# Lower expert row of each token fetched and joined in the expert stage; final norm of tiles 1, 3 and 5 on ScalarE and GpSimd

### Which function is being tuned?

```python
top_v, top_i = lax.top_k(logits, TOP_K)                # TOP_K = 2 of 8 experts
gates = jax.nn.softmax(top_v, axis=-1)
...
y = lax.ragged_dot(jax.nn.silu(a) * b, w2, sizes)      # each token at its experts
y = y * gates.reshape(-1)[order][:, None].astype(y.dtype)
out = jax.ops.segment_sum(y, tok, num_segments=n)
return x + out.reshape(B, T, D)
...
y = _rmsnorm(x, p['final_norm'])                       # x * rsqrt(mean(x*x) + eps) * g
```

### What does the change do?

In the last job of the expert stage, GpSimd loads the residual rows of tiles 0 to 7 into memory that is free by then, and, once the job's up products are done, gathers each token's row with the lower slot number, five tiles at a time. VectorE multiplies each by its gate and adds it to the residual (`join`), one tile for each down tile. The final stage gathers only the row with the higher slot number (both for tile 8). Routing sorts slots and gates by slot number. For tiles 1, 3 and 5 ScalarE multiplies by the norm's factor and GpSimd by the gain. The final tiles live in the joined rows, without a ring of three buffers. ScalarE starts the final stage with a square root on one element.

```diff
+EARLY = NT - 1
+EARLY_ROWS = 5
+BY_POOL = (1, 3, 5)
...
+                dve.tensor_tensor(slots[:, 0, :], slotf[:, 0, :], slotf[:, 1, :], ALU.min)
+                v(dve.tensor_tensor(slots[:, 1, :], slotf[:, 0, :], slotf[:, 1, :], ALU.max))
...
                     copy_down(j, i, u)
+                    if join and 2 * i + u:
+                        join(2 * i + u - 1)
...
+            if join:
+                join(EARLY - 1)
...
                 def leave_last():
+                    sp.wait_ge(joined, EARLY)
                     sp.wait_ge(yr_copied, PRE + YFILLS * NE)
...
+                def early_frames():
+                    for t in range(EARLY):
+                        pool.dma_start(r["frames"](t), m["h_dram"][t * P:(t + 1) * P, :]).then_inc(frames_loaded, 16)
+                def early_outputs(joins):
+                    for t in range(EARLY):
+                        if t >= EARLY_ROWS:
+                            pool.wait_ge(joined, joins + t - EARLY_ROWS + 1)
+                        pool.indirect_dma_start(out=early_rows[:, t % EARLY_ROWS, :], out_offset=None, in_=m["y_dram"],
+                                                in_offset=bass.IndirectOffsetOnAxis(ap=r["slot"][:, 0, t:t + 1], axis=0)).then_inc(early_gathered[t % EARLY_ROWS], 16)
...
                     if j < NE - 1:
                         gather(j + 1)
+                    else:
+                        pool.wait_ge(x_turned, PRE + KD * NE)
+                        early_frames()
                     if j:
                         leave(j - 1)
+                    if j == NE - 1:
+                        for u in range(2):
+                            pool.wait_ge(tile_done[u], PRE + NP * j + NF)
+                        early_outputs(0)
...
+                def join(t, nth=0):
+                    i = t % EARLY_ROWS
+                    if t == 0:
+                        dve.wait_ge(frames_loaded, 16 * EARLY * (nth + 1))
+                    dve.wait_ge(early_gathered[i], 16 * (early_of(i) * nth + t // EARLY_ROWS + 1))
+                    dve.scalar_tensor_tensor(out=r["frames"](t), in0=early_rows[:, i, :], scalar=r["gate"][:, 0, t:t + 1], in1=r["frames"](t),
+                                             op0=ALU.mult, op1=ALU.add).then_inc(joined, 1)
...
 def final_stage(nc, m, io, r):
                 for t, (s, n) in enumerate(TILES):
-                    for a in range(TOP_K):
-                        pool.indirect_dma_start(out=y[0:n, t, a, :], out_offset=None, in_=m["y_dram"],
-                                                in_offset=bass.IndirectOffsetOnAxis(ap=r["slot"][0:n, a, t:t + 1], axis=0)).then_inc(gathered[t], 16)
+                    pool.indirect_dma_start(out=y[0:n, t, :], out_offset=None, in_=m["y_dram"],
+                                            in_offset=bass.IndirectOffsetOnAxis(ap=r["slot"][0:n, 1, t:t + 1], axis=0)).then_inc(gathered[t], 16)
...
+                for nth, t in enumerate(BY_POOL):
+                    pool.wait_ge(scaled, PRE + nth + 1)
+                    pool.tensor_tensor(x(t), x(t), gain[:, :], ALU.mult).then_inc(pool_ready, 1)
...
-                    sp.dma_start(xh[0:n, t, :], m["h_dram"][s:s + n, :]).then_inc(x_loaded[t], 16)
...
+                def scale(t):
+                    act.wait_ge(factor_ready, PRE + BY_POOL.index(t) + 1)
+                    act.activation(x(t), x(t), ACT.Copy, scale=rinv[:, t:t + 1]).then_inc(scaled, 1)
+
+                act.activation(warm[:, :], m["eps"][:, :], ACT.Sqrt)
...
+                    if t - 1 in BY_POOL:
+                        scale(t - 1)
...
-                    if t >= 3:
-                        dve.wait_ge(stored[t % 3], PRE + 16 * (t // 3))
-                    xo = x[0:n, t % 3, :]
-                    v(dve.scalar_tensor_tensor(out=xo, in0=y[0:n, t, 0, :], scalar=r["gate"][0:n, 0, t:t + 1], in1=xh[0:n, t, :], op0=ALU.mult, op1=ALU.add))
-                    dve.scalar_tensor_tensor(out=xo, in0=y[0:n, t, 1, :], scalar=r["gate"][0:n, 1, t:t + 1], in1=xo, op0=ALU.mult, op1=ALU.add).then_inc(mixed, 1)
+                    dve.wait_ge(gathered[t], 16)
+                    dve.scalar_tensor_tensor(out=x(t)[0:n, :], in0=y[0:n, t, :], scalar=r["gate"][0:n, 1, t:t + 1], in1=x(t)[0:n, :], op0=ALU.mult, op1=ALU.add).then_inc(mixed, 1)
```

More of the change, by code:

```diff
@@ L2211, in _ @@
                 sp.wait_ge(zero_set, PRE + 1)
-                for i in range(KF // 2):
-                    sp.dma_start(m["y_dram"][i * ZERO_ROWS + MAIN:(i + 1) * ZERO_ROWS + MAIN, :].rearrange("(a p) c -> p a c", a=2),
+                for i in range(ZERO_PIECES):
+                    at = i * ZERO_ROWS + MAIN - RANK_CAPS[-1]
+                    sp.dma_start(m["y_dram"][at:at + ZERO_ROWS, :].rearrange("(a p) c -> p a c", a=2),
                                  zeros[:, :, :].broadcast_to([ZERO_ROWS // 2, 2, D])).then_inc(tail_zeroed, 16)
-                sp.wait_ge(tail_zeroed, PRE + 16 * (KF // 2))
+                sp.wait_ge(tail_zeroed, PRE + 16 * (ZERO_PIECES))
             @block.tensor
@@ L2400 @@
 ZERO_ROWS = 224
+ZERO_PIECES = -(-(SLOTS - MAIN + RANK_CAPS[-1]) // ZERO_ROWS)
 def job_tiles(cap):
@@ L2422, in route_stage @@
         chosen = [st.sb(f"chosen{i}", [P, NT, n]) for i, (c, n) in enumerate(job_tiles(FIRST_CAP))]
-        first_slot, idsf = st.sb("first_slot", [P, NT]), st.sb("idsf", [P, NT])
+        idsf = st.sb("idsf", [P, NT])
         first_ids = r["first_ids"]
@@ L2430, in route_stage @@
         at_rank, square = st.sb("at_rank", [P, NE, NE]), st.sb("square", [P, NE, NE])
-        slotf = st.sb("slotf", [P, TOP_K, NT])
+        slotf, slots, order, share = (st.sb(n, [P, TOP_K, NT]) for n in ("slotf", "slots", "order", "share"))
         jobsf = st.sb("jobsf", [P, JOBS + 1])
@@ L2601, in _ @@
                 v(dve.tensor_reduce(slotf[:, 1, :], two[:, :, :], AX.X, ALU.add))
-                v(dve.tensor_tensor(first_slot[:, :], slotf[:, 0, :], slotf[:, 1, :], ALU.min))
+                dve.tensor_tensor(slots[:, 0, :], slotf[:, 0, :], slotf[:, 1, :], ALU.min)
+                v(dve.tensor_tensor(slots[:, 1, :], slotf[:, 0, :], slotf[:, 1, :], ALU.max))
                 dve.wait_ge(numbers_l, PRE + 16)
@@ L2605, in _ @@
                     dve.tensor_tensor(chosen[i][:, :, :], numbers[:, c:c + n].unsqueeze(1).broadcast_to([P, NT, n]),
-                                      first_slot[:, :].unsqueeze(2).broadcast_to([P, NT, n]), ALU.is_equal).then_inc(chosen_ready, 1)
-                dve.tensor_copy(r["slot"][:, :, :], slotf[:, :, :]).then_inc(slots_ready, 1)
+                                      slots[:, 0, :].unsqueeze(2).broadcast_to([P, NT, n]), ALU.is_equal).then_inc(chosen_ready, 1)
+                dve.tensor_copy(r["slot"][:, :, :], slots[:, :, :]).then_inc(slots_ready, 1)
+                dve.tensor_tensor(order[:, 0, :], slotf[:, 0, :], slotf[:, 1, :], ALU.is_le)
+                v(dve.tensor_tensor(order[:, 1, :], slotf[:, 0, :], slotf[:, 1, :], ALU.is_gt))
                 v(dve.tensor_tensor(square[:, :, :], at_rank[:, :, :].rearrange("p e r -> p r e"), by_col(index), ALU.mult))
@@ L2620, in _ @@
                 v(dve.reciprocal(m1[:, :], m1[:, :]))
-                v(dve.tensor_tensor(r["gate"][:, 0, :], m1[:, :], rtok[:, :], ALU.mult))
-                dve.tensor_tensor(r["gate"][:, 1, :], r["gate"][:, 0, :], e21[:, :], ALU.mult)
+                dve.tensor_tensor(m1[:, :], m1[:, :], rtok[:, :], ALU.mult)
+                v(dve.tensor_tensor(share[:, :, :], order[:, :, :], e21[:, :].unsqueeze(1).broadcast_to([P, TOP_K, NT]), ALU.mult))
+                dve.tensor_tensor(slotf[:, 0, :], order[:, 0, :], share[:, 1, :], ALU.add)
+                v(dve.tensor_tensor(slotf[:, 1, :], order[:, 1, :], share[:, 0, :], ALU.add))
+                dve.tensor_tensor(r["gate"][:, :, :], slotf[:, :, :], m1[:, :].unsqueeze(1).broadcast_to([P, TOP_K, NT]), ALU.mult)
                 dve.tensor_tensor(r["mean_scale"][:, :], root[:, :], root[:, :], ALU.mult).then_inc(root_set, 1)
@@ L2650, in expert_stage @@
         by_gain = lambda k: m["gains"][:, G_FFN1 + k:G_FFN1 + k + 1]
+        early_rows = hx[:, :, :, :].rearrange("p a k c -> p (a k c)").rearrange("p (i c) -> p i c", c=D)
         raw = st.sb("raw", [P, 2, 2, KH, P])
@@ L2662, in expert_stage @@
         y_stored, last_stored = st.sem("y_stored", pre=False), st.sem("last_stored")
+        frames_loaded, joined = st.sem("frames_loaded", pre=False), st.sem("joined", pre=False)
+        early_gathered = [st.sem(f"early_gathered{i}", pre=False) for i in range(EARLY_ROWS)]
+        early_of = lambda i: len(range(i, EARLY, EARLY_ROWS))
         x_bank = lambda k, cap: (pa, pb)[k // 2 % 2][:, k % 2, 0:cap]
@@ L2666, in expert_stage, with jobs @@
         tile_done = w_used[1]
-        def jobs(eng, job):
+        def jobs(eng, job, again=None):
             n_jobs = eng.value_load(r["jobs"][0:1, JOBS:JOBS + 1], min_val=NE, max_val=JOBS)
@@ L2676, in jobs, with in_turn @@
                         job(j)
```

(85 more changed lines are left out.)

### What does the profiler show before the change?

The page is one execution under the profiler, slowest core; times in us unless marked ns, Lnnn a source line. Parts: engine busy times, 40 slices in busy tenths (PEclk is TensorE's granted clock), DMA queues, the critical chain, the costliest instruction groups (busy, mean ns, idle before and its releaser), DMA issues. The chain is left out here.

```text
span 4431.6 us, 86070 instructions
## 1 busy us (share of the span) xinstructions
PE 4140.9 (93%) x34147; PEld 3960.9 (89%) x34147; DVE 2275.8 (51%) x3004; ACT 1734.1 (39%) x3045; POOL 994.0 (22%) x774
## 2 busy tenths in 40 slices
PE   7999998998988999899888889999999999999993
PEld 6999997887978999899875778999999999999993
DVE  5666665765445444432436544444454544545554
ACT  5863332555213222321115325434343434444442
POOL 2434212433434444333311222000000000000001
PEclk9999999999999999999989989999999999999996
DMA  3223687565411222442212126556566666666675
GB/s 92 79 84 93 172 225 201 140 169 163 130 58 59 69 88 75 129 129 77 58 36 72 41 78 157 160 156 173 162 173 172 180 177 184 181 180 193 181 208 202
DMA packets 976529, 593.22 MB, mean 134 GB/s; under 512 B 114961, under 2 KB 934770, under 8 KB 976290
## 3 DMA queue, kind: packets, MB, share of 16 engines
q1 hardware_dynamic: 907392, 533.53, 42.7%
q10 hardware_dynamic: 60162, 30.09, 2.6%
q0 software_dynamic: 8736, 26.26, 1.8%
HBM read 493.67 MB, written 95.72 MB: 133 GB/s over the span
## 5 line engine op out<-in xcount | busy, mean ns | idle before, releaser
L2909 DVE TENSOR_TENSOR experts_w<-experts_raw,experts_w 128x1024 fp32r<-128x1024 f32 x352 | 415.5, 1221 | 143.1 <-ACT experts_w L2873 143.1
L210 PE MATMUL experts_pa<-experts_hx,experts_w 128*128 128x264 f32 (+6 forms) x1408 | 411.5, 292 | 2.9 <-DVE experts_w L2909 2.9
L210 PE MATMUL experts_pd<-experts_hid,experts_w 128*128 128x264 f32 (+6 forms) x1408 | 410.0, 291 | 0.0
L212 PE MATMUL experts_pa<-experts_hx,experts_w 128*128 128x264 f32 (+6 forms) x1408 | 408.8, 290 | 0.0
L210 PE MATMUL experts_pb<-experts_hx,experts_w 128*128 128x264 f32 (+6 forms) x1408 | 408.7, 290 | 0.0
L211 PE MATMUL experts_pa<-experts_hx,experts_w 128*128 128x264 f32 (+6 forms) x1408 | 408.5, 290 | 0.0
L211 PE MATMUL experts_pd<-experts_hid,experts_w 128*128 128x264 f32 (+6 forms) x1408 | 408.4, 290 | 0.0
L212 PE MATMUL experts_pd<-experts_hid,experts_w 128*128 128x264 f32 (+6 forms) x1408 | 408.1, 290 | 0.0
L212 PE MATMUL experts_pb<-experts_hx,experts_w 128*128 128x264 f32 (+6 forms) x1408 | 408.0, 290 | 0.0
L211 PE MATMUL experts_pb<-experts_hx,experts_w 128*128 128x264 f32 (+6 forms) x1408 | 407.6, 289 | 0.0
L210 PE MATMUL ffnup_pm<-ffnup_x_hi,ffnup_w 128*128 128x272 f32 x1232 | 361.4, 293 | 32.8 <-DVE ffnup_x_lo L1688 20.7
(11 more groups left out here) (461 smaller groups left out, 11171.4 us busy)
## 6 DMA issues: line engine op xcount, KB each, us to landing
experts_raw<-in_moe_w SPq DMA_DIRECT2D x352, 512.0 KB, 4.8
experts_raw<-in_moe_w SPq DMA_DIRECT2D x128, 704.0 KB, 5.9
projected<-proj_out SPq DMA_DIRECT2D x48, 544.0 KB, 3.8
proj_w<-in_gdn_w_in ACTq DMA_DIRECT2D x48, 512.0 KB, 4.0
ffnup_raw<-in_ffn_w SPq DMA_DIRECT2D x44, 512.0 KB, 4.8
ffndown_w<-in_ffn_w SPq DMA_DIRECT2D x32, 704.0 KB, 4.6
mixout_w<-in_gdn_w_out SPq DMA_DIRECT2D x32, 512.0 KB, 3.7
ffndown_raw<-hidden SPq DMA_DIRECT2D x44, 272.0 KB, 4.1
```

The source lines that it names most:

```text
L210: pe.matmul(out, as_r(w_hi), as_r(x_hi), start=first, stop=False, skip_group_check=resumed)
L212: return pe.matmul(out, as_r(w_lo), as_r(x_hi), start=False, stop=last, skip_group_check=resumed)
L2909: dve.tensor_tensor(as_r(w[:, u, 1, x, 0:KD, :]), raw[:, x, u, 0:KD, :], w[:, u, 0, x, 0:KD, :], ALU.subtract).then_inc(split[x][u], 1)
```

### What were the times without the change?

| | us |
|---|---|
| median of three runs (4424.2 to 4433.28) | 4430.34 |
| the profiled execution | 4433.12 |
| its span | 4431.6 |
| TensorE matmul busy in the span | 4140.9 |
| VectorE busy | 2275.8 |
| ScalarE busy | 1734.1 |
| GpSimd busy | 994.0 |
| gathers, queue q0, of 16 DMA engines' span | 1.8% |
| last stage: first instruction to end of the span | 4366.43 to 4431.6 |

### Faster or slower?

The edit saved 0.51% of the run time.

The kernel takes 4406.8 us (median of five runs, 4405.62 to 4411.66) for 4430.34 us before: a ratio of 0.9949, 95% interval 0.9936 to 0.9963, which is 23.5 us less. The profiled execution took 4405.62 us, with a span of 4403.8 us.

What follows compares the result with a forecast made beforehand. Taken to bound the kernel: TensorE, always busy in the last down products, then the final stage as a bare tail. 4373 + 23.5 + 2 + 3.6 = 4402, with 3 us of stall 4404 us, range 4396 to 4417.

Steps and rivals of the forecast that it cites:

- The joins cost nothing on the way because VectorE is half idle in the last down products: Last down products: eight joins of 1.28 us fit VectorE's idle half, read as busy 54 of 106 us.
- The way to end slower: Eight down tiles: bursts starve weight loads, TensorE stalls some 5 us in each, 40 us against 29, at 4441; slower 0.02.
- A burst of residual loads stalls TensorE for 3 us: Last down products: a 4 MB burst takes 14 us at 284 GB/s, weight loads lag, 3 us of stall taken.
- The first mix starts 5 us behind the first gather's issue: Final stage: first mix some 5 us after the first issue, near 4373, for 16.6 us before.
- The sum: Final stage's end: 4373 + 23.5 + 2 + 3.6 = 4402 for 4431.6, before the stall allowance.
- 16.6 us before: Final stage before the change: first gather issued at 4367.2, first mix said to start only at 4383.7.
- VectorE has 16 x 1.28 = 20.5 us of large work, 3 us of small and 2 us of ring: Final stage: 9 mixes, one extra for tile 8 and 6 scalings, about 3 us small operations, 2 us added.
- 2 us of ring: Final stage: 2 us added because ScalarE, with about 18.5 us of work, is in a dependent ring with VectorE.
- 3.6 us from the last scaling to the end: End of the final stage: last scaling ends at 4428.0, 3.6 us before the end of the span; kept in the sum.
- the 29 of the forecast: Final stage: a gain of about 29 us, 4402 for 4431.6, before 3 us of stall.
- forecast gain of 26 us: Whole kernel: net gain 26 us, to 4404, after 3 us of stall is taken from about 29 us.

### Why was the prediction right on the time, and which steps missed?

The main cause of the 23.5 us is the last stage, which nothing else overlaps: it shrank from 65.2 to 41.5 us, 23.6 us less. VectorE sets its length: from the first mix on it has 27 large operations of 1.28 us before and 16 after, and its waits of 8.1 us for stores are gone. Step by step the length was (from the third line on, the kernels also have the sorted slots and the smaller edits of the change):

| last stage | us |
|---|---|
| before | 65.2 |
| no ring of three buffers | 58.0 |
| residual rows fetched in the last expert job, no ring | 49.4 |
| lower expert row fetched and joined there as well | 38.3 |
| tiles 1, 3, 5 scaled by ScalarE and GpSimd as well (the change) | 41.5 |

Point by point:

- *The joins cost nothing on the way because VectorE is half idle in the last down products.* Right, though the stretch that was read for it (VectorE busy 54 of 106 us) is nearly half up products. In the down products alone VectorE was busy 23.0 of 59 us before and 32.7 after, the DMA engines 0.54 and 0.76, and TensorE 59.0 of 59.0 us in both. From the first job's first turning of rows to the last stage the two kernels took 1436.1 and 1436.0 us.
- *The way to end slower: bursts starve the weight loads, a join waits for its gather ahead of a weight split, and TensorE stalls 5 us in each of eight down tiles.* It did not happen: in those 59 us ScalarE waited 3.6 us for weights, no join waited for its gather, and TensorE had no gap.
- *A burst of residual loads stalls TensorE for 3 us.* There was no stall: in the 22 us around the burst the DMA engines went from 0.45 to 0.96 busy and from 125 to 308 GB/s, and TensorE stayed busy in all 22 us. A loss of 2.5 us stands somewhere else, in the first of the eight jobs (expert stage 1695.1 us for 1692.6). Sorting the two slots of each token slows the weight loads that run beside the scatters of the token numbers. Sorted slots alone, put into the kernel before, raised TensorE's wait for weights there from 2.9 to 5.6 us, lengthened the expert stage by 2.8 us and brought the time to 1.0013 (1.0004 to 1.0023) of before. In the changed kernel with all scaling on VectorE, going back to unsorted slots for the scatters took that wait from 8.9 to 2.9 us and the expert stage from 1698.8 to 1693.3 us. That 3 us allowed and 2.5 us lost are nearly equal is luck.
- *The first mix starts 5 us behind the first gather's issue.* It took 7.1 us. The sum itself used 4373, which is 5.8 us behind the issue, so it was 1.3 us short. The comparison with 16.6 us before was misread: the chain of waits enters tile 1's mix at 4383.8, whereas tile 0's ran at 4378.7, 11.5 us after the first issue. The chain shows the piece that was waited for last, not the first of its kind. The sum was built forward from the issue, so the misreading did not enter it.
- *VectorE has 16 x 1.28 = 20.5 us of large work, 3 us of small and 2 us of ring.* This step failed: 30.2 us for 25.5. The 16 operations took 26.7 us, since three ran beside a GpSimd multiply and took 3.36 us, 3 x 2.08 = 6.2 us more; the 5 us for small operations and ring were 3.5. With all nine tiles scaled by VectorE there are 19 large operations, all of 1.28 us, and this stretch takes 27.1 us. So in the last stage giving three scalings away cost 3.2 us, where 3 x 1.28 = 3.8 us were to be saved; 6.2 - 3.8 = 2.4 us of it are accounted for, the rest is not placed. In a kernel with all scaling on VectorE and three GpSimd multiplies on spare data, run once, one VectorE operation took 7.19 us and the stage 5.9 us more. The whole times do not show the 3.2 us: with all scaling on VectorE the kernel took 4413.4 us, more than the 4406.8 of the change, by what it lost ahead of the last stage; with the scatters by unsorted slots as well it took 4406.8 us. The Trainium skill, page "SBUF — State Buffer", section "Who interferes with whom", says that a VectorE instruction with two inputs in SBUF contends with a GpSimd instruction that reads SBUF, that the port pair they share is an exclusive lock, and that the order of issue decides which of them blocks. The changed kernel's trace agrees: the long operations read two tiles in SBUF, start 0.4 to 0.5 us behind a multiply, and end 1.1 us behind the multiply's end, which is most of an operation's 1.28 us. With the spare multiplies the wait is the same, but the order of the records is not: there the held operation's record begins 0.5 us ahead of the first multiply's, while a gather instruction is on GpSimd, so that run does not show which engine was first.
- *3.6 us from the last scaling to the end.* 3.55 us.

From the first gather's issue to the end the sum had 35 us and the trace 40.9: 1.3 us too little up to the first mix and 4.7 us in VectorE's stretch. So the last stage gave 23.6 us, and not the 29 of the forecast. The first issue itself came 4.3 us earlier than in the sum, because the profiled execution reached the expert stage 6.6 us earlier and lost 2.5 us in it; no run gives a cause for the 6.6 us. Against the forecast gain of 26 us stand 23.6 us gained in the last stage and 2.5 us lost in the first job, 21.1 us together. The medians differ by 23.5 us; the other 2.4 us are not placed and lie within the interval of the ratio (16 to 28 us). That they point towards the forecast is luck too.

### What carries over to other kernels?

Work in a tail that nothing overlaps is worth its full length. Move what does not depend on the last result into the last busy stretch: here two transfers and one multiply-add per tile gave 19.7 of 65.2 us beyond the 7.2 us of the freed buffers, and TensorE stayed busy in the stretch that took them in. Before an elementwise operation is handed to GpSimd to relieve VectorE, look at what VectorE runs beside it: with two-input operations on both, three multiplies cost VectorE 6.2 us in the last stage to save 3.8. Read how much room an engine has in the stretch where the work will land, and not in one that begins earlier: VectorE was busy 23 of 59 us there, and 54 of 106 in the stretch that was read. When a change reorders indices, look again at every transfer that uses them, also far from where the change is meant to act.

### What did the runs show of the hardware that was not expected?

- A GpSimd multiply of 128x1024 f32 stops a two-input VectorE operation instead of slowing it: 3.36 us and 7.19 us for 1.28 us, by one and by three multiplies, and in each of the four cases VectorE ends 1.1 us behind the last multiply. Three multiplies in a row, 1.9 us each with the gain as both inputs, did not let VectorE in between them. The multiplies of a tile by the gain took 2.7 to 2.8 us; each began 0.5 to 0.6 us before the VectorE scaling ahead of it had ended, and whether they were held in turn is not shown.
- Eighteen scatters of 4 bytes per row change how fast the transfers beside them go, by which of a token's two slots is in the first nine scatters and which in the last nine: 163 and 164 GB/s by first and second choice, 122 and 127 GB/s by lower and higher slot, at a DMA busy share of 0.81 to 0.87 in all four.
- The stages ahead of the experts differ by more than some of the effects: the expert stage started at 2667.2 to 2676.8 us in the eight profiled executions, one of each kernel, and whether the kernel or the execution decides is not shown. Effects of 3 us in 4,400 are read from stretches of the trace, not from whole times.
